# Joining small stages, norming an FFN output on chip and reordering loads in a two-layer decoder step

## The diff under test

In `setup` the 22 stores are gone. In `attend_a` the loads of the sample and of the gates move into the walk of the order, and VectorE waits for the gates of its group of chunks alone:

```diff
-            for dst, src in ((kdec_s, ...), (qdec_s, ...), (dmask_s, ...), (sdec_s, ...)): ...
-            for half in range(2): ...                      # the six state loads
-            load_mem_s(0)
-            load_mem_v(0)
-            for i in range(N):
-                sp.dma_start(zg[:, i], z[chunks[i]][:, Z_G:Z_M]).then_inc(zg_in, 16)
             for u in order:
                 if u[0] == "rs" and u[1] + 2 < N:
...
+                elif u[0] == "i":
+                    if u[1] == 0:
+                        load_sample_states()
+                    elif u[1] == 1:
+                        load_mem_s(0)
+                        load_mem_v(0)
+                    load_gates(u[1])
```

`ffn_up` splits its product itself and stores both parts in the layout in which `ffn_down` reads them (pieces of 512 bytes):

```diff
+                    act.wait_ge(y_done, f + 1)
+                    need(act, y_stored[u], 32 * i)
+                    nc.scalar.activation(y_parts[0][:, u], y[:], ACT.Copy).then_inc(y_hi_done, 1)
...
-                    nc.vector.tensor_tensor(y[:, u], cp[:, 0], cp[:, 1], ALU.mult).then_inc(y_done, 1)
+                    nc.vector.tensor_tensor(y[:, 0:TOK], cp[:, 0], cp[:, 1], ALU.mult).then_inc(y_done, 1)
+                    dve.wait_ge(y_hi_done, f + 1)
+                    nc.vector.tensor_tensor(y_parts[1][:, u], y[:], y_parts[0][:, u].bitcast(F32), ALU.subtract)...
...
-                    pool.dma_start(at(y_t, f)[:, 0:TOK], y[:, u]).then_inc(y_stored[u].sem, 16)
+                    for dst, part in zip(y_out, y_parts):
+                        pool.dma_start(at(dst.rearrange("t p k c -> k p t c"), f), part[:, u]...)
```

`ffn_down` loads both parts (two DMAs of 1408 KB an item), keeps the first half of the output on chip and norms a tile when its second half is there:

```diff
+            load_w(0, range(WS))
+            load_y(0)
+            load_w(0, range(WS, W))
+            load_y(1)
+            sp.dma_start(post[:], post_gain.broadcast_to([P, D])).then_inc(post_in, 16)
+            for t in range(2):
+                load_x(t)
+            for i in range(2, len(items)):
+                if i == TILES - 1:
+                    load_w(1, range(WS))
+                load_y(i)                     # waits until TensorE has used item i - 2
+                if i == TILES:
+                    load_w(1, range(WS, W))
+                if TILES + 2 <= i:
+                    load_x(i - TILES)
...
+            act.wait_ge(eps_set, 1)           # ScalarE
+            split_w(0)
+            for t in range(TILES):
+                if t == T1:
+                    split_w(1)
+                keep_half(t)                  # PSUM -> half[:, t], Square with sum
+            for t in range(TILES):
+                norm_o(t)                     # Square of the second half in PSUM, Sqrt
+                norm_h(t)                     # DMA of h; with n_out: Square of h, Sqrt, DMA of the normed h
...
+            def tile(t):                      # VectorE, waits shortened
+                V.tensor_tensor(stat[:, t, 2:3], ..., ALU.add);  V.reciprocal(stat[:, t, 4:5], ...)
+                for n, src in enumerate((half[:, t], product(t))):
+                    V.scalar_tensor_tensor(out=ys[:, n * NC:n * NC + NC], in0=src, ..., in1=post[...], ...)
+                V.tensor_tensor(xs[:, t % 2], xs[:, t % 2], ys[:], ALU.add).then_inc(h_done, 1)
+                if n_out is None:
+                    return
+                V.reciprocal(stat[:, t, 7:8], ...);  V.tensor_scalar(ys[:], xs[:, t % 2], ..., ALU.mult)
```

The K/V `project` reads the normed rows (`rows=dict(src=tiles(h_n), plain=True)`) and only turns them; `normalise` is gone, layer 1's `ffn_down` writes y. `gates`, `queries` and `page_gates` are one stage with one order (`gz` gate logits, `w` weight block, `q` query item, `gt`/`gl`/`gs` the tokens' gates, `ph`/`pt`/`po`/`pg`/`pf` the pages' gates); query weights come and are split in eight blocks of 128 columns:

```diff
+    extras = {(0, 2): [("gt",), ("gl",)], (1, 0): [("ph",)], (1, 1): [("gs",)], (2, 0): [("pt",)], (2, 1): [("po",)]}
+    for h in range(H_FOX):
+        extras.setdefault((2 + (h + 2) // S, (h + 2) % S), []).append(("pg", h))
+        extras.setdefault((2 + (h + 3) // S, (h + 3) % S), []).append(("pf", h))
+    order = [("gz",), ("w", 0), ("w", 1)]
+    for c in range(KD):
+        for s in range(S):
+            order.append(("q", c, s))
+            if s == 0 and c + 2 < KD:
+                order.append(("w", c + 2))
+            order += extras.get((c, s), [])
```

In `attend_b` the page stream's total counts as 8/9 of itself, so that the prompt's units come earlier beside the pages, and the last batch's 12 stores are shared by SyncE and GpSimd:

```diff
-    order = merged(prompt_units(), page_units())
+    order = merged(prompt_units(), page_units(), 8 / 9)     # in merged: totals[1] *= end
...
+            sp.wait_ge(bo_done, DB)
+            for h in range(LAST):                            # LAST = 6
+                store_sample(sp, DB - 1, h).then_inc(last_stored, 16)
+            sp.wait_ge(last_stored, 16 * LAST)
```

More of the change, by code:

```diff
@@ L1608, in _, with ffn_down @@
             for u in range(U):
-                y_stored[u].wait_all(pool, 16 * steps)
+                y_stored[u].wait_all(pool, 32 * steps)
     g.close()
-def ffn_down(g, y_t, w_down, outs):
+def ffn_down(g, y_in, w_down, x, post_gain, h_out, n_out):
     nc = g.nc
     g.open("ffn_down")
-    N = D // NC
     K2 = 2
@@ L1660, in _ @@
-            for x, (n, t) in enumerate(items):
-                early = WS if t == 0 and n > 0 else 0
-                load_w(n, range(early))
-                load_y(x)
-                if t == 0:
-                    load_w(n, range(early, W // 2 + 1))
-                if t == 1:
-                    load_w(n, range(W // 2 + 1, W))
+                    i = n * W + j
+                    need(sp, w_lo_done, (i - WS + 1) * K2)
+                    sp.dma_start(raw[:, i % WS], w_down[n, :, j * K2:j * K2 + K2, :]).then_inc(w_in[i % WS], 16)
@@ L1699, in _ @@
+            act.wait_ge(eps_set, 1)
[7 more added lines that the diff above has]
+                norm_h(t)
+            for s in range(2):
+                act.wait_ge(h_stored[s], 16 * len(range(s, TILES, 2)))
+                if n_out is not None:
+                    act.wait_ge(n_stored[s], 16 * len(range(s, TILES, 2)))
         @block.vector
@@ L1720, in _ @@
+            split_w(0)
+            split_w(1)
+            dve.wait_ge(half_sum, TILES)
+            dve.wait_ge(post_in, 16)
+            for t in range(TILES):
+                tile(t)
         @block.tensor
         def _(pe):
-            for x, (n, t) in enumerate(items):
-                pe.wait_ge(y_lo_done, x + 1)
-                need(pe, z_out, x - 7)
+            for i, (n, t) in enumerate(items):
+                pe.wait_ge(y_loaded[i % 2], 32 * (i // 2) + 32)
+                if i >= 8:
+                    if i - 8 < TILES:
+                        pe.wait_ge(half_out, i - 7)
+                    else:
+                        pe.wait_ge(o_normed, 2 * (i - 8 - TILES) + 2)
@@ L1736, in _, with queries @@
                     last.then_inc(z_done, 1)
-        @block.gpsimd
-        def _(pool):
-            for x, (n, t) in enumerate(items):
-                pool.wait_ge(z_out, x + 1)
-                pool.dma_start(outs(n, t)[0][0], z[:, x % 2]).then_inc(stored[x % 2].sem, 16)
-            for s in range(2):
-                stored[s].wait_all(pool, 16 * len(items) // 2)
     g.close()
-def gates(g, a, w_f, gain, b_f, logf_out, fgt):
+def queries(g, a, w, gain, w_f, b_f, pages, cache_f, t_in, q_t, logf_out, fgt, fg_out):
@@ L1752, in gates @@
     nc = g.nc
[L1753 removed]
+    g.open("queries")
     a_hi, a_lo = a
[L1755 to L1761 removed]
@@ new lines, in _ @@
+            for u in order:
+                if u[0] == "w" and u[1] >= RS:
+                    load_w(u[1])
+            for half in range(2):
+                sp.wait_ge(fg_done, 2 * H_FOX - 1 + half)
+                sp.dma_start(fg_out.rearrange("h (x b) (g k) -> x (b g) h k", x=2, k=PAGE)[half], fg[:, half]).then_inc(
+                    fg_stored, 16)
+            sp.wait_ge(fg_stored, 32)
+        @block.gpsimd
+        def _(pool):
+            pool.wait_ge(lf_done, 1)
+            pool.dma_start(logf_out.rearrange("(t p) h -> p t h", p=P), lf[:]).then_inc(logf_stored.sem, 16)
+            logf_stored.wait_all(pool, 16)
```

737 lines of the change are left out of this document (397 added, 340 removed).

## The program it belongs to

```python
def trunk(x, ...):
    h = x
    # layer 0: retention (6 heads, chunks of 128 tokens) beside 4-head memory attention
    a = rmsnorm(h, g_mix_pre[0]);  o, S = retention_mixer(a, w_in_a, w_out_a, mem_k, mem_v, ret_state, pos)
    h = h + rmsnorm(o, g_mix_post[0])
    f, buf = conv_ffn(rmsnorm(h, g_ffn_pre[0]), ...);  h = h + rmsnorm(f, g_ffn_post[0])
    # layer 1: forgetting attention (12 heads of 64) over one shared K/V, beside memory attention
    z = rmsnorm(h, g_kv) @ w_kv          # keys, values, and 12 gate logits per token
    logf = log_sigmoid(z[..., -12:] + b_f);  F = cumsum(cached logf, logf)
    a = rmsnorm(h, g_mix_pre[1]) @ w_in_b    # queries of both attentions
    s = q @ k.T / 8 + F_q - F_k;  o = softmax(causal(s)) @ v
    h = h + rmsnorm(cat(o, m) @ w_out_b, g_mix_post[1])
    f, buf = conv_ffn(rmsnorm(h, g_ffn_pre[1]), ...);  return h + rmsnorm(f, g_ffn_post[1])
def conv_ffn(a, ...):                    # up 1024 -> 2*2816, causal width-3 convolution, gelu(gate)*val, down 2816 -> 1024
    ...
def rmsnorm(x, g): return x * rsqrt(mean(x*x) + 1e-6) * g
```

## Baseline

| | us |
|---|---|
| median of three runs | 3678.17 |
| profiled execution | 3681.63 |
| its span | 3680.0 |
| TensorE busy | 3142.3 (85%) |
| VectorE busy | 1338.2 (36%) |
| ScalarE busy | 1006.9 (27%) |
| GpSimd busy | 317.8 (9%) |
| mean granted TensorE clock | 0.924 |

### Its profile

The page is one execution under the profiler, slowest core; times in us unless marked ns, Lnnn a source line. Parts: engine busy times, 40 slices in busy tenths (PEclk is TensorE's granted clock), DMA queues, the critical chain, the costliest instruction groups (busy, mean ns, idle before and its releaser), DMA issues. The chain is left out here.

```text
span 3680.0 us, 49396 instructions
## 1 busy us (share of the span) xinstructions
PE 3142.3 (85%) x18433; PEld 2588.5 (70%) x18433; DVE 1338.2 (36%) x2364; ACT 1006.9 (27%) x2003; POOL 317.8 (9%) x717
## 2 busy tenths in 40 slices
PE   5995869799999699797967888888497999996994
PEld 4884658799999588685953444444287999995883
DVE  3211645344444323331113444443243444443223
ACT  4221444222222223331202333333232221222222
POOL 0010210011000000000000111111200000110000
PEclk9997869899999799898978999999798999997997
DMA  5214333211111435440129999998432111105354
GB/s 194 95 70 157 94 137 117 86 70 70 69 56 44 164 119 167 150 152 33 46 90 334 355 357 355 349 329 322 150 115 94 56 70 70 70 36 173 124 162 171
DMA packets 281838, 540.13 MB, mean 147 GB/s; under 512 B 32753, under 2 KB 160114, under 8 KB 271682
## 3 DMA queue, kind: packets, MB, share of 16 engines
q1 hardware_dynamic: 251874, 453.53, 36.2%
q0 software_dynamic: 24608, 65.45, 4.7%
q10 hardware_dynamic: 5184, 18.88, 1.3%
HBM read 450.92 MB, written 86.85 MB: 146 GB/s over the span
## 5 line engine op out<-in xcount | busy, mean ns | idle before, releaser
L1565 PE MATMUL ps<-a_lo,ffn_up_w_hi 128*128 128x364 f32 (+1 forms) x2112 | 468.0, 330 | 27.7 <-DVE ffn_up_w_lo L1525 27.7
L1565 PE MATMUL ps<-a_hi,ffn_up_w_hi 128*128 128x364 f32 (+1 forms) x2112 | 467.5, 330 | 0.0
L1565 PE MATMUL ps<-a_hi,ffn_up_w_lo 128*128 128x364 f32 (+1 forms) x2112 | 467.1, 330 | 0.0
L1565 PEld LDWEIGHTS ps<-a_lo,ffn_up_w_hi 128*128 128x128 f32 x2112 | 367.9, 189 | 28.5 <-DVE ffn_up_w_lo L1525 28.5
L1730 PE MATMUL ps<-ffn_down_w_hi,ffn_down_y_lo 128*128 128x512 f32 x792 | 312.9, 395 | 75.2 <-DVE ffn_down_w_lo L1705 75.2
L1565 PEld LDWEIGHTS ps<-a_hi,ffn_up_w_hi 128*128 128x128 f32 x2112 | 367.8, 189 | 0.0
L1565 PEld LDWEIGHTS ps<-a_hi,ffn_up_w_lo 128*128 128x128 f32 x2112 | 367.5, 188 | 0.0
L1510 ACT ACTIVATE ffn_up_up<-ps 128x364 f32<-128x364 f32 (+1 forms) x264 | 101.2, 457 | 835.3 <-PE ps L1565 835.3
L1731 PE MATMUL ps<-ffn_down_w_hi,ffn_down_y_hi 128*128 128x512 f32 x792 | 311.3, 393 | 0.0
L1732 PE MATMUL ps<-ffn_down_w_lo,ffn_down_y_hi 128*128 128x512 f32 x792 | 311.2, 393 | 0.0
L1543 DVE TENSOR_SCALAR ffn_up_cp<-ffn_up_up,ffn_up_tp 128x1024 f32<-128x1024 f32 x88 | 71.6, 814 | 576.8 <-ACT ffn_up_us L1512 576.8
(11 more groups left out here) (309 smaller groups left out, 4467.6 us busy)
## 6 DMA issues: line engine op xcount, KB each, us to landing
attend_b_kr<-in_cache_kt SPq DMA_DIRECT2D x256, 384.0 KB, 7.1
attend_b_vr<-in_cache_v SPq DMA_DIRECT2D x256, 384.0 KB, 8.8
ffn_down_yr<-y_t SPq DMA_DIRECT2D x36, 1408.0 KB, 6.7
ffn_up_raw<-in_w_up SPq DMA_DIRECT2D x44, 1024.0 KB, 5.0
y_t<-ffn_up_y POOLq DMA_DIRECT2D x44, 544.0 KB, 3.0
ffn_down_raw<-in_w_down SPq DMA_DIRECT2D x44, 512.0 KB, 6.3
attend_b_fg<-fg SPq DMA_DIRECT2D x32, 384.0 KB
z_a<-project_z POOLq DMA_DIRECT2D x45, 256.0 KB, 2.3
```

Source lines behind the costliest of these rows:

```text
L1565: last = nc.tensor.matmul(g.ps[:, 3 * x + j, 0:cn], w, m[:, k, c0:c0 + cn], start=(k == 0 and n == 0), stop=(k == KD - 1 and n == 2))
```

## Expected

TensorE, busy 85% of the span, was taken as the bound, and the page stream in `attend_b`. Terms −4−22−12−3−50−41−39 sum to −171 from 3681.6: 3510.6, by the median 3507 us; range 3474 to 3548.

## Timing with the edit

New time over old: 0.9657, so faster.

The changed kernel takes 3548.22 us (median of four runs, 3547.28 to 3558.93), the kernel before 3677.68 in the same session: ratio 0.9657, 95% interval 0.9633 to 0.968. It is faster by 129.5 us; forecast were 171, and the time lies 0.2 us above the top of the range. The profiled execution took 3548.84, its span is 3547.2.

What follows compares the result with a forecast made beforehand.

Steps and rivals of the forecast that it cites:

- (a): `attend_b`, last batch: its V groups, waiting for slots with prompt units between, take 32 us in place of 48.2: −16.
- −4: `attend_b`, last batch: its softmax no longer has prompt units between its steps, −4 us.
- the exit: `attend_b`, last V product to next stage: six stores in place of 16, 11.8 us for 32.8, −21.
- Rival B: `attend_b` becomes bound by chains: denser prompt costs 0.6 us a page group, +34, 3541; chance 0.17.
- setup: Start: without 22 stores the next stage's first weight load comes about 4.1 us earlier, −4.
- the FFN: `ffn_up` and `ffn_down`: 0 in the steps of `ffn_up`, −6 us a layer where they meet, −12 in all.
- the wait in `attend_a`: VectorE's 22.51 us wait for chunk 2's tables and rows goes, about 0.5 stays: −22.
- the hand-over from `ffn_up`: `ffn_up`'s end to `ffn_down`'s start: +6.2 at the end, −9.4 and −2.5 in items, taken −6 us a layer.
- the joined stages: Small stages from gate logits to pages in one stage: gaps go, 161.4 us for 211.1, taken −50.
- the end: Last product to kernel end: 7.9 us for 47.4, without stage change and `normalise`, −39.
- C: The FFN hand-over gives nothing and the `attend_a` wait keeps 4: about +25 us, 3532; chance 0.13 with another case.
- D: Slower than before: a step's two stores, 1.18 MB, outlast the step and `ffn_up` waits for buffers; chance 0.03.

Runs made afterwards that it cites:

- factor 1.0: Changed kernel with the prompt's density factor 1.0 in place of 8/9 and half of the page bytes after the first slot fill: 3525.98 us, one run.
- the factor alone: Kernel before with the prompt's density factor 8/9 as its only edit: 3672.56 us, ratio 0.9987.
- the factor undone: Changed kernel with the prompt's density factor 1.0 in place of 8/9, all else as changed: 3553.13 us, ratio 0.9663.
- 0.97: Changed kernel with the prompt's density factor in `attend_b` at 0.97 in place of 8/9: 3528.69 us, ratio 0.9596.

## Afterwards

### Why the prediction was off

**The step that failed** is this one on `attend_b`: "TensorE's share rises from 85% to at most 96%, so the pages still set the pace: cost 0." It put the cost of the denser prompt at nothing, since it read the 15% in which TensorE stood as slack that prompt units could fill. Measured are +34 us, 30.5 of them with this one line in the kernel before. The 15% are the ends of short chains (scores to VectorE, softmax on ScalarE, transposition, copy, product), and every prompt unit brings such waits of its own: 66 of its 355 us. The waits of the kernel before, 5.1 us for V pages among 54, were there to be read. The page stream's share of 1.01 was true and did not mean that it alone set the pace: with half of the bytes V 0 to 7 shrinks by 1.7% (3.5% at factor 1.0), not by half. The full queue here showed that loads were issued as early as the slots allowed; which side was the limit showed when one of them was made lighter.

**The gain (a) was no gain.** −16 and −4 came nearly as written (−17.2), but as work moved, not removed. TensorE's list from the stage's first product to its last matmul, the memory tile's after the V products included, takes 688.0 before, 693.2 with the factor alone, 696.7 in the changed kernel and 694.6 with the factor undone. The order hardly changes this sum. I should have asked what TensorE did in the 48 us: it was busy for 36 of them, and the prediction's reason, that each V waits for a slot, is not in the trace. Only the exit, where TensorE had nothing left, was to be had (−22.2 for −21).

**The numbers.** Rival B was sized right (0.6 a group, +34; measured 0.64 in the first five batches, +34 in all) and had 0.17. The measured time is 7 above its 3541. By the spans it is 4: setup gave 1.5 less, the FFN 1.4, `attend_b` 1.6 and the untouched stages 3.6, against 3.9 more elsewhere. The other 3 are the step to the median: 3.4 were taken off for it, and the changed kernel's median lies only 0.6 below its profiled execution. The top of the range lay too close behind B for these, and that the miss is as small as 0.2 us is chance.

**What held**: the wait in `attend_a`, the hand-over from `ffn_up` (+6.1 at its end where 6.2+1.9=8.1 were summed, −9.3 in the items of layer 0 and −12.9 in layer 1 where −13.8 were, the first product's 1.9 counted at the end of `ffn_up`), the joined stages within 1 us, the end within 0.2. C and D did not come: `ffn_up`'s steps are as long as before (530.0 us from its first to its last product, 530.3 before), and no step waits for its 1.18 MB of stores. `attend_a`'s −23.9 is partly luck, for the profile of before had the longer of its two values. The Trainium skill, "SBUF — State Buffer", section "SBUF: two separate sides", says that a VectorE operation with two inputs in SBUF holds the port pair that it shares with GpSimd only against a GpSimd operation that reads SBUF. The two-input subtraction of this change stands ahead of the stores in each step, and no run here shows a stall.

### What to carry to other kernels

A full DMA queue beside an engine that is 85% busy doesn't say which of the two sets the pace; where two streams share an engine's list, price a denser stream with its busy time and the waits that its own lines show. Sort the idle time of the busy engine by what ended it before calling it slack. Before calling a stretch a wait, look at what the engine did in it: work that is moved out of a tail comes back ahead of it, and only the time in which the engine has nothing left can be won. Where the gain is in hiding an end, make the shift as small as the end: 0.97 gave 19.5 us more than 8/9.

### What the runs showed of the hardware

The same instructions of `attend_a` lasted 179.0 to 191.5 us from one profile to the next, with mean granted clocks of 0.79 and 0.69 over the stage at the two ends. TensorE's busy time for the same 1000 matmuls went from 125.4 to 144.0 us, while the time in which it stood stayed within 47.5 to 54.1. So one profile of this stage can't weigh a change of 10 us by its length; the standing time can. In the first five batches of `attend_b` the granted clock was 0.92 in both runs with less work for TensorE, and 0.94 in the two with the same order and all of its work. A load of the memory tile's K landed 12.5 us after its issue with full pages ahead of it, and 5.7 with half pages.
